# Hybrid encoder layer on 8 cores: square sums of chunk 2 behind the first unit, smaller weight casts, first W_out in the attention's tail, last embedding ahead of the last residual

### What is the reference?

```python
# x (2, 8192, 1024) f32, 8 heads x 64, D_FF 4096, PLE_DIM 256, Q_BLOCK 128
hn = rms_norm(h, g_mix_pre)
u, q, k, v = split(hn @ w_in)                       # 512 channels each
y_pool = pool_mixer(u, w_pool, pool_scale)
for each block of 128 queries:                      # stick-breaking attention
    z = (q @ k.T) * 64 ** -0.5
    log_fail = where(mask, log_sigmoid(-z), 0)      # mask: s < t
    after = reverse_cumsum(log_fail) - log_fail
    a = where(mask, exp(log_sigmoid(z) + after), 0)
    o = a @ v
y_sb = rms_norm(o per head) * g_sb
h = h + rms_norm(concat[y_pool, y_sb] @ w_out, g_mix_post)
m = square(relu(rms_norm(h, g_mlp_pre) @ w_up)) @ w_down
h = h + rms_norm(m, g_mlp_post)
gate = sigmoid(h @ w_gate)
h = h + gate * rms_norm(p @ w_ple, g_ple)
```

### Which lines change?

Four places of the plan are changed. (1) The sums of squares of chunk 1's two halves (x_sq 4 to 7, root 2 and 3) leave the start list and become side items of m = 15, and all side items of m = 15 (x_sq 4 to 11, root 2 to 5) are put ahead of the item v_mm(2, 1, 0), that is, behind unit 0's sigmoid and ahead of the second value projection of the new chunk; the W_in loads 16 to 23 of SyncE are issued behind x_sq 7 in place of the start. (2) The casts of W_up (8 of 128 rows) and W_down (16 of 256 rows) become 32 of 32 rows and 32 of 128 rows, eight per block of m = 10 to 3. (3) SyncE issues the load of yh(0) and the first two of H at o_sq of m = 0, and TensorE does the first W_out (wout 0) ahead of o_ss of m = 0. (4) The embedding matmul of the last token block with its norm goes into the last window, behind the gate product of the block before; its result lies in another buffer (lastC).

```diff
--- before.py
+++ after.py
@@ -103,6 +103,9 @@
 def side_items(m):
 
     out = []
+    if m == 15:
+        for h in (2, 3):
+            out += [("x_sq", 2 * h), ("x_sq", 2 * h + 1), ("root", h)]
     if m >= 2:
         for h in (2 * (17 - m), 2 * (17 - m) + 1):
             out += [("x_sq", 2 * h), ("x_sq", 2 * h + 1), ("root", h)]
@@ -111,7 +114,7 @@
     if m == 8:
         out += [("xu_load", LATE[0]), ("xu_load", LATE[1])]
     if 3 <= m <= 10:
-        out += [("w_cast", 3 * (10 - m) + i) for i in range(3)]
+        out += [("w_cast", 8 * (10 - m) + i) for i in range(8)]
     if m == 0:
         out += [("w_last",)] + [("wo_scale", s) for s in range(8)]
     return out
@@ -155,8 +158,6 @@
                 plan.flush()
                 plan.items += side[item]
     plan.flush()
-    for h in (2, 3):
-        plan.items += [("x_sq", 2 * h), ("x_sq", 2 * h + 1), ("root", h)]
 
 
 def make_plan():
@@ -195,6 +196,9 @@
                 share = (k - first + 2) / (last - first + 2)
                 while True:
                     between = not parts or parts[0][2]
+                    if m == 15 and parts and parts[0][0] == ("v_mm", 2, 1, 0):
+                        while side:
+                            plan.items.append(side.pop(0))
                     if tail and k >= tail_at and (between or tail[0][0] not in ("o_ss", "o_rb")):
                         plan.add(tail.pop(0))
                         tail_at = k + 1
@@ -248,6 +252,8 @@
         extra[5] += [("ple", old), ("sq", "ple", old), ("rt", "ple", old), ("stt", "ple", old)]
         extra[6] += [("gate", old), ("sig", old)]
         extra[7] += [("gmul", old), ("add", "ple", old), ("store", old)]
+    if new == NM:
+        extra[7] += [("ple", b), ("sq", "ple", b), ("rt", "ple", b), ("stt", "ple", b)]
     if new < NM:
         extra[0] = [("wout", new)] + extra[0]
         extra[1] = [("sq", "mix", new), ("rt", "mix", new), ("stt", "mix", new), ("add", "mix", new)] + extra[1]
@@ -272,7 +278,7 @@
         plan += window(b)
     o = NM - 1
     plan += [("sq", "mlp", o), ("rt", "mlp", o), ("stt", "mlp", o), ("add", "mlp", o), ("bf", "gate", o),
-             ("tr", "gate", o), ("ev", "gate", o), ("ple", o), ("sq", "ple", o), ("rt", "ple", o), ("stt", "ple", o),
+             ("tr", "gate", o), ("ev", "gate", o),
              ("gate", o), ("sig", o), ("gmul", o), ("add", "ple", o), ("store", o)]
     return plan
 
@@ -404,6 +410,7 @@
         H = [XT[:, 0:2048].bitcast(F32), XT[:, 2048:4096].bitcast(F32), FB[:, 0:1024]]
         GAIN = [FB[:, 1024:2048], FB[:, 2048:3072]]
         tmpC = HB[:, 0:2048].bitcast(F32)
+        lastC = H[NM % 3]
         hnC = HB[:, 2048:3072].bitcast(BF16)
         reluC = [ATS[:, 0:512], ATS[:, 512:1024]]
         WPLE = VV[:, :].bitcast(BF16).rearrange("p (a c) -> p a c", a=2)
@@ -565,13 +572,37 @@
                 e0.dma_start(out=stage, in_=w_in[kc * 128:(kc + 1) * 128, lo:hi]
                              ).then_inc(d_win[k] if k < 16 else d_winu, 16)
 
+            def load_h(b):
+                if b >= 3:
+                    e.wait_ge(d_out[b % 3], 16 * (b // 3))
+                elif b < 2:
+                    e.wait_ge(s_wos, 8)
+                e0.dma_start(out=H[b % 3], in_=xk[512 * (15 - b):512 * (15 - b) + 128, :]).then_inc(d_h[b % 3], 16)
+
+            def load_yh(b):
+                m = 15 - b
+                if b > 0:
+                    done(e, t_wout, "wout", b - 1)
+                else:
+                    e.wait_ge(s_bg, FILL[("yp", 0)] + 1)
+                e.wait_ge(d_yp, 16 * 16)
+                e.wait_ge(d_ys, 16 * (b + 1) if b < 14 else 16 * 16)
+                e0.dma_start(out=yhrow, in_=yscr[m]).then_inc(d_yh, 16)
+
...
             load_xs(0)
             load_xs(1)
             for k in range(8):
                 load_w_in(k)
             load_xs(2)
             load_xs(3)
-            for k in range(8, 24):
+            for k in range(8, 16):
                 load_w_in(k)
             for item in PLAN:
                 kind = item[0]
@@ -579,6 +610,13 @@
                     for n in range(item[1] + 1, min(item[1] + 5, 64)):
                         if xs_of(n)[2] == item[1]:
                             load_xs(n)
+                    if item[1] == 7:
+                        for k in range(16, 24):
+                            load_w_in(k)
+                elif kind == "o_sq" and item[1] == 0:
+                    load_yh(0)
+                    load_h(0)
+                    load_h(1)
                 elif kind == "w_last":
                     e.wait_ge(s_bg, half_end(31) + 1)
                     for s in range(2):
@@ -598,7 +636,7 @@
                 elif kind == "value" and UNITS[item[1]] in ((0, 0, 15), (0, 1, 15), (0, 2, 15), (0, 3, 15)):
                     r = UNITS[item[1]][1]
                     e.wait_ge(s_av, item[1] + 1)
-                    e.wait_ge(d_wc, 16 * 24)
+                    e.wait_ge(d_wc, 16 * 64)
                     if r < 2:
                         e0.dma_start(out=WUP[:, 4 * r:4 * r + 4, :],
                                      in_=wuscr[512 * r:512 * (r + 1), :].rearrange("(a p) c -> p a c", p=128)
@@ -608,33 +646,6 @@
                                      in_=wdscr[2048 * (r - 2):2048 * (r - 1), :].rearrange("(a p) c -> p a c", p=128)
                                      ).then_inc(d_big[r], 16)
 
...
-            load_yh(0)
-            load_h(0)
-            load_h(1)
             e.wait_ge(s_ge, N_UNITS)
             load_gain(0)
             load_gain(1)
@@ -718,12 +729,12 @@
                         e0.tensor_tensor(out=HRT, in0=HSS, in1=HALF, op=ALU.pow).then_inc(s_oroot, 1)
                 elif kind == "w_cast":
                     i = item[1]
-                    if i < 8:
-                        e0.dma_start(out=wuscr[128 * i:128 * (i + 1), :],
-                                     in_=w_up[128 * i:128 * (i + 1), :]).then_inc(d_wc, 16)
+                    if i < 32:
+                        e0.dma_start(out=wuscr[32 * i:32 * (i + 1), :],
+                                     in_=w_up[32 * i:32 * (i + 1), :]).then_inc(d_wc, 16)
                     else:
-                        e0.dma_start(out=wdscr[256 * (i - 8):256 * (i - 7), :],
-                                     in_=w_down[256 * (i - 8):256 * (i - 7), :]).then_inc(d_wc, 16)
+                        e0.dma_start(out=wdscr[128 * (i - 32):128 * (i - 31), :],
+                                     in_=w_down[128 * (i - 32):128 * (i - 31), :]).then_inc(d_wc, 16)
                 elif kind == "w_last":
                     e.wait_ge(s_bg, half_end(31) + 1)
                     for kc in range(2):
@@ -763,6 +774,18 @@
 
         def tensor_program(e0):
             e = Waiter(e0)
+
+            def mixer_output(item):
+                b = item[1]
+                e.wait_ge(d_yh, 16 * (b + 1))
+                e.wait_ge(t_gmul, so_far("gmul", item))
+                for hf in range(2):
+                    for kc in range(8):
+                        inst = e0.matmul(PX[:, hf * 512:(hf + 1) * 512], lhsT=yh[:, kc, :],
+                                         rhs=WOUT[:, kc, hf * 512:(hf + 1) * 512],
+                                         start=(kc == 0), stop=(kc == 7))
+                inst.then_inc(t_wout, 1)
+
             e.wait_ge(d_cst, 16)
             e.wait_ge(d_csf, 16)
             e.wait_ge(d_idf, 16)
@@ -882,6 +905,12 @@
                     inst.then_inc(s_bg, 1)
                 elif kind == "o_ss":
                     m = item[1]
+                    if m == 0:
+
+                        e.wait_ge(s_wos, 8)
+                        e.wait_ge(s_ats, N_UNITS)
+                        e.wait_ge(s_oout, 16)
+                        mixer_output(("wout", 0))
                     bank, out_sem, before, f = fill("o_ss", m)
                     e.wait_ge(out_sem, before)
                     e.wait_ge(s_osq, 16 - m)
@@ -955,16 +984,8 @@
             e.wait_ge(s_oout, 16)
             for item in TPLAN:
                 kind = item[0]
-                if kind == "wout":
-                    b = item[1]
-                    e.wait_ge(d_yh, 16 * (b + 1))
-                    e.wait_ge(t_gmul, so_far("gmul", item))
-                    for hf in range(2):
-                        for kc in range(8):
-                            inst = e0.matmul(PX[:, hf * 512:(hf + 1) * 512], lhsT=yh[:, kc, :],
-                                             rhs=WOUT[:, kc, hf * 512:(hf + 1) * 512],
-                                             start=(kc == 0), stop=(kc == 7))
-                    inst.then_inc(t_wout, 1)
+                if kind == "wout" and item[1] > 0:
+                    mixer_output(item)
                 elif kind == "tr":
                     done(e, t_bf, "bf", *item[1:])
                     e.wait_ge(t_stt, so_far("stt", item))
@@ -1283,7 +1305,9 @@
                     e.wait_ge(t_rt, u + 1)
                     e.wait_ge(d_gain[v % 2], 16 * (v // 2 + 1))
```

(62 more changed lines are left out.)

### What does the profiler show before the change?

One profiled execution on the slowest core, in us unless ns is written; L12 is line 12 of the kernel. 1 busy time (PEld: TensorE's weight loads), 2 busy tenths in 40 slices (PEclk: granted clock), 3 DMA queues, 4 the chain that ended last, 5 costly groups with the idle time before them and its releaser, 6 DMA issues.

```text
span 2023.6 us, 47809 instructions; the slowest of 8 cores (2002.2 to 2023.6 us)
## 1 busy us (share of the span) xinstructions
PE 1741.1 (86%) x16799; PEld 1085.6 (54%) x16799; DVE 1422.2 (70%) x2112; ACT 1217.0 (60%) x1761; POOL 212.9 (11%) x344
## 2 busy tenths in 40 slices
PE   2699987998989998989899886647999999999996
PEld 1465554555555555554545454435666666666663
DVE  1478996998889888999999999952344343344342
ACT  2266675788788888888888888852232333233331
POOL 1111110120011111010000000000011010010100
PEclk9899998999999999999999999978999999999997
DMA  9863437664342323223101014351122221222220
GB/s 215 173 124 54 76 72 96 104 88 83 56 68 49 64 54 64 49 44 63 38 12 15 4 25 142 143 203 58 65 81 69 72 96 60 71 96 70 72 75 32
DMA packets 111813, 156.72 MB, mean 77 GB/s; under 512 B 17928, under 2 KB 88072, under 8 KB 110048
## 3 DMA queue, kind: packets, MB, share of 16 engines
q1 hardware_dynamic: 62304, 113.34, 17.4%
q0 software_dynamic: 49280, 40.33, 16.0%
HBM read 181.38 MB, written 29.36 MB: 104 GB/s over the span
## 4 chain that ended last, share of the span: by engine, by line
PE 54%; DVE 20%; issue 13%; ACT 6%; DMA 2%; POOL 2%; SPq 1%; DVEq 1%; ACTq 0%; POOLq 0%
DVE HB L1269 14%; PE BG L985 9%; PE Z L999 8%; PE PX L928 7%; PE BG L823 4%; PE PX L945 4%; PE BG L792 4%; PE Z L913 4%; PE PX L1022 3%; PE PX L964 3%; PE BG L853 2%; DVE HB L1275 2%; DVE HB L1286 2%; ACT HB L1173 2%; ACT FB L1140 1%
## 5 line engine op out<-in xcount | busy, mean ns | idle before, releaser
L1269 DVE TENSOR_TENSOR_SCAN HB<-FB,HB 128x257 f16<-128x257 f32 x960 | 669.8, 743 | 51.0 <-ACT FB L1140 32.8
L1140 ACT ACTIVATE FB<-Z 128x1024 f32<-128x1024 f32 x544 | 560.0, 1029 | 112.3 <-DVE HB L1275 98.1
L928 PE MATMUL PX<-IDF,HB 128*128 128x128 f32 x2176 | 346.1, 283 | 112.3 <-DVE HB L1275 77.0
L1275 DVE TENSOR_TENSOR HB<-HB,FB 128x512 f16<-128x512 f16 x544 | 395.6, 727 | 0.0
L1147 ACT ACTIVATE ATS<-PX 128x512 f32<-128x512 f32 x544 | 327.5, 602 | 94.3 <-PE PX L928 87.2
L928 PEld LDWEIGHTS PX<-IDF,HB 128*128 128x128 f32 x2176 | 247.1, 144 | 230.9 <-issue 213.6
L1194 ACT ACTIVATE ATS<-BG 128x512 f32<-128x512 f32 x128 | 76.5, 597 | 335.2 <-PE BG L985 335.2
L945 PE MATMUL PX<-ATS,BIG 128*64 128x128 f16 x4352 | 232.5, 228 | 1.9 <-ACT R L1120 0.9
L913 PE MATMUL Z<-BIG,QTB 64*128 64x512 bf16 x1088 | 215.6, 393 | 0.8 <-DVE QTB L1248 0.8
L1322 DVE TENSOR_TENSOR UT<-ATS 128x512 bf16<-128x512 f32 x64 | 44.3, 692 | 218.6 <-ACT ATS L1194 218.6
L945 PEld LDWEIGHTS PX<-ATS,BIG 128*64 128x64 f16 x4352 | 141.8, 109 | 96.4 <-issue 96.4
(11 more groups left out here) (110 smaller groups left out, 1668.4 us busy)
## 6 DMA issues: line engine op xcount, KB each, us to landing
BIG<-xk SPq DMA_DIRECT2D x64, 512.0 KB, 4.9
FB<-g_post SPq DMA_DIRECT2D x48, 512.0 KB, 3.9
XT<-xt POOLq DMA_DIRECT2D x32, 512.0 KB, 8.9
wuscr<-w_up POOLq DMA_DIRECT2D x8, 1024.0 KB, 22.0
wdscr<-w_down POOLq DMA_DIRECT2D x16, 512.0 KB, 7.2
BIG<-wuscr SPq DMA_DIRECT2D x2, 4096.0 KB, 13.2
BIG<-wdscr SPq DMA_DIRECT2D x2, 4096.0 KB, 14.7
XT<-xk SPq DMA_DIRECT2D x11, 512.0 KB, 3.4
```

The costliest lines, as they stand in the source:

```text
L928: inst = e0.transpose(GT[:, (hh * 2 + j) * 128:(hh * 2 + j + 1) * 128], hw[k % 3][:, hh, 1 + 128 * j:129 + 128 * j], IDF[:, :])
L1140: e0.activation(out=fb[k % 3][:, :, 2:514], in_=Z[k % 2][:, :].rearrange("p (h t) -> p h t", h=2), func=AF.Sigmoid, scale=-0.125).then_inc ...
L1269: e0.tensor_tensor_scan(out=h[:, hh, 0:514:2], data0=f[:, hh, 0:514:2], data1=f[:, hh, 1:514:2], initial=init, op0=ALU.mult, op1=ALU.mult) ...
L1275: e0.tensor_tensor(out=h[:, :, 3:514:2], in0=h[:, :, 0:512:2], in1=f[:, :, 2:514:2], op=ALU.mult).then_inc(s_ge, 1)
```

### How fast was the old version?

| | before |
|---|---|
| median of 3 runs | 2028.03 us (2026.99 to 2029.55) |
| profiled execution | 2025.47 us, span 2023.6 us on its slowest core (core 4) |
| spans of cores 0 to 7 | 2008.6, 2016.0, 2019.5, 2004.2, 2023.6, 2002.2, 2020.9, 2006.2 us |
| busy share, core 4 | PE 86%, VectorE 70%, ScalarE 60%, GpSimd 11% |
| DMA over the span | 156.72 MB, mean 77 GB/s |
| attention's last scan / first W_out matmul, core 4 | 1340.9 us / 1364.98 us |

### What was predicted before the run?

Through the attention TensorE and VectorE were taken to share the bound, with the token phase TensorE's. Terms of -8, -5, -1 and -4 us summed to -18 us, from 2028.03 us to 2010 us, range 2000 to 2020 us.

### Did it help?

The kernel needs nearly the same time, 0.33% less.

| | before | changed |
|---|---|---|
| median | 2028.03 us (9 runs) | 2022.46 us (9 runs) |
| ratio to before | | 0.9967, 95% interval 0.9954 to 0.9979 |
| span of the slowest core in the profile | 2023.6 us (core 4) | 2021.2 us (core 1) |
| spans of cores 0 to 7, changed | | 2006.9, 2021.2, 2014.0, 2005.0, 2014.6, 2006.6, 2005.6, 2013.7 us |

The kernel became faster by 0.33%, about 6.7 us by the ratio, where 18 us were forecast; 2022.46 us lies outside the forecast range of 2000 to 2020 us.

A forecast was written before the change was run, and what follows sets the result against it.

The forecast's parts named there:

- start: Before the first turn: TensorE's xt half about 8 us sooner, squares on VectorE take 2 to 3 back; term -8 us.
- casts: Attention, weight casts: pieces a quarter as large shorten the worst TensorE gap, next slowest core only 3 us faster; term -5 us.
- first W_out: After attention: operand issued 8 us earlier still queues behind 4 MB of W_down, head norms wait behind W_out; term -1 us.
- last embedding: End of token phase: embedding before the last gate leaves the chain, 6.0 us out, about 1.7 back; term -4 us.
- strongest other side: Gap returns whatever the cast size, VectorE stalls on squares' loads, W_out delays head norms 5 us: 2033 us; slower 0.04.
- two squares leaving the way of the second scan: Start: the two squares at 94.70 us leave the path ahead of the second scan and give about 2 us.
- the gap: Attention, core 4: 12.22 us lost without a releaser while three large casts are in flight, read as late instructions.

### Why was the prediction right in its direction and wrong in its size?

The prediction added four terms: start -8, casts -5, first W_out -1, last embedding -4 us, in all -18; the kernel became about 6.7 us faster. The main cause is that only two of the four gains arrived. Per stage, in the mean of the cores, the change gave +0.3 us in the start, -3.8 in the attention, +6.0 between attention and token phase, -4.1 in the token phase. Of the 16 us that are missing in this sum, the start has 8.3, where VectorE stood still for 12.10 us for loads of square sums that had been moved ahead, and the first W_out has 7.0. With both losses taken out of the changed kernel the mean span fell by 16.9 us from that of the kernel before (start -9.1, attention -4.6, bridge +0.8, token phase -3.8), nearly the 18 us of the sum. In its words on the strongest other side the prediction named both losses (VectorE stalled by the squares' loads, W_out holding up the head norms by 5 us), but its sum has 2 to 3 us for the first and nothing for the second.

**The start: the step that failed.** The mechanism forecast was that TensorE gets chunk 2's xt half about 8 us sooner once eight W_in loads are out of the way. It did: 8.3 us after its issue instead of 17.7. The price was mis-sized. The prediction charged 2 to 3 us for eight squares on VectorE ahead of the key evictions (in fact six; x_sq 4 and 6 are ScalarE's). But x_sq 8 to 11 reuse the buffers of x_sq 4 to 7, so that their loads are requested only as those end, from 63.9 us on, and they land beside the xt halves: VectorE waited 12.10 us for the first. Key eviction 80.60, first turn 98.19: all that was won was lost on an engine that could have gone on to the evictions. With x_sq 8 to 11 alone put back, the first turn came at 88.8 us in the mean instead of 97.5, and the later stages kept it. Of the 2 us credited for two squares leaving the way of the second scan 0.7 arrived on the slowest cores: from the first key eviction to the first turn it took 17.6 us (80.60 to 98.19), against 18.3 with the squares put back (72.07 to 90.34). The rest went to the matmuls that TensorE did right behind its wait of 10.98 us, 3.50 us at a granted clock of 0.50 instead of 1.91.

**The first W_out: the second step that failed.** The prediction saw that the operand lands behind 4 MB of W_down whatever its own time of issue, and that the head norms would stand behind W_out, and then put "a few us either way", -1. The first is right: with the operand ahead of those 4 MB in the same queue it landed in 3.55 us instead of 13.55. But while the operand does not come much sooner, putting its consumer first loses: the head norms, which had run ahead of it, move behind it, and behind them the store and the load of the gains, whose 4.30 us on the slowest core had been hidden as well. W_out started 2.4 us sooner after the last output copy (16.1 us in the mean against 18.5), and from its start to the first W_up matmul it took 8.4 us longer (25.6 against 17.2), which makes the 6.0 us. With W_out behind the norms again the stretch was 36.0 us instead of 41.7, so that the order accounts for 5.7 of them. The Trainium skill, "DMA: Bandwidth & Descriptors", section on queues, rings and completion order, says that on each DMA engine descriptors are consumed in ring order, though completion is not first in, first out for the issuing engine as a whole. By that rule the operand's small share on each engine starts only behind W_down's; 3.55 against 13.55 us agrees.

**The casts: right in the stage.** Forecast -5 us; in the two traces with large casts TensorE's gaps without a releaser add to 6.2 and 7.7 us per core and the attention takes 1239.7 and 1244.1 us; in the six with small ones they are 0.9 to 2.7 us and it takes 1233.6 to 1237.9. The difference of the means is 1241.9 - 1235.8 = 6.1 us. The two single traces of the kernel before and the changed one show 3.8 of it. With the small casts alone in the kernel before the mean span of the cores fell by 5.4 us (3.1 to 7.7) over nine and eleven executions, and the ratio was 0.9983 (0.9958 to 1.0009), so the term is shown in the stage and in the mean of the cores and not in the time of the slowest one. The prediction's "a quarter as large" holds for W_up (2 MB of source to 512 KB); W_down's pieces were halved (1 MB to 512 KB).

The prediction read the gap as instructions that come late behind the casts, and the traces bear that out. In the kernel before TensorE resumed on core 4 at 328.64, after 12.22 us, and between 316 and 329 us two packets of instructions were fetched; the larger one (16 KB) ended 1.4 us before that moment, while GpSimd's queue, which carries the casts, held the DMA engines. DMA queues of core 4, 326 to 329 us (queue, kind: packets, MB, share of 16 engines):

```profile
q0 software_dynamic: 18, 0.30, 83.4%
q8 instruction: 1, 0.02, 2.2%
```

The moment in which TensorE goes on, in the timeline of the same core:

```profile
328.64 1.01 PE L823 MATMUL BG<-XT,WIN 128*128 128x256 bf16 x4 [12.22 <-issue]
```

It is so in every trace. The eight traces have 48 such gaps of more than 2 us (24 in the two with large casts, 24 in the six with small ones), and each ends 0.7 to 1.6 us after a 16 KB packet of the instruction queue q8 has ended, though such a packet comes only once in 13 us or so. In the changed kernel, core 1, the gap of 5.70 us that ends at 702.42 has its packet in the window 699.5 to 702.5 us:

```profile
q8 instruction: 1, 0.02, 1.9%
```

The Trainium skill, "Runtime: NRT & Kernel Launch", section on instruction fetch mechanics, says that an engine's instructions are refilled in 16 KiB blocks by its own DMA queue, mostly hidden. The traces agree with the blocks; most are hidden here as well, but these 48 are not. That the large casts make more and longer gaps is shown by the kernels that differ in them alone. All 24 gaps of the large casts stand beside the 2 MB pieces of W_up, from 315 to 464 us, and none beside the 1 MB pieces of W_down from 508 us on; whether that is their size or the code that runs there was not tried.

**The last embedding: right.** Forecast 6.0 us out of the chain and 1.7 back, -4; the token phase went from 640.0 to 635.9 us, and lies within 635.1 and 637.0 us on every core of every kernel that had this part.

**From the mean to the slowest core.** The ratio of 0.9967 is 6.7 us, more than the 1.7 us by which the mean spans of the two traces differ. The attention varies by some 14 to 17 us between the cores of one trace and decides which is the slowest. The mean itself is hardly a chance of one trace: the changed kernel's mean span over eight executions is 2010.3 us, and that of the kernel before on two other chips 2012.2 and 2012.7 over twelve and eleven, about 2 us more. Their slowest cores differ by 4 us (2019.4 against 2023.7 and 2023.4). On those chips the kernel before also took 2 to 3 us less than on the changed kernel's (2024.99 and 2025.60 against 2028.03), which would about make up the 6.7; why the slowest core gains more than the mean, and why the chips differ, is not settled.

### What carries over to other kernels?

When an item is moved ahead in an engine's list, follow its own inputs: if its load waits for a buffer that the items just ahead of it free, it brings a full load latency to everything behind it. Before a consumer is pulled forward, find what holds its operand; if that is not its time of issue but a large transfer ahead of it in the same queue, swap the two loads, and leave the work that fills the wait where it is. Bulk transfers in the background can be worth splitting even where no engine waits for them in the list, as 2 MB casts lengthened gaps that the chain of waits shows without a releaser: look for a packet of instructions that ends just before the engine goes on.

### What did the runs show of the hardware that was not expected?

- One 256 KB load landed 3.55 us after its issue ahead of 4 MB in its queue, and 13.55 us (21.92 on the slowest core of another kernel) after it when issued right behind them.
- Transfers issued after it in the same queue seem to slow it too: where the gains' load (2 x 512 KB) was issued while the operand was in flight (the kernel before, and the kernels with W_out behind the head norms), W_out started 18.5 to 19.1 us after the last output copy in the mean; where it came later (the changed kernel, the one with the squares back and the one with the large casts back), 16.1 to 16.3. Why is open; it wasn't tried alone.
- With casts in pieces of 2 MB (W_up) and 1 MB (W_down) of source the attention's chain of waits had 6 to 8 us per core in gaps of 2 to 14 us, all of them beside the 2 MB pieces; with pieces of 512 KB it had 1 to 3.
- TensorE stood still until a 16 KB packet of instructions had come: all 48 such gaps end 0.7 to 1.6 us after one.
- Behind a wait of 10.98 us TensorE's sixteen matmuls of 128x256 took 3.50 us at a granted clock of 0.50, against 1.91 us.
